# Gate products in float32r passes, modulation fetches two tiles forward, and a longer lag of the output products in the second attention of a fused block kernel

**Trace summary.** How to read it: one execution, slowest core, us unless ns; L and a number is a source line. 1 busy time by engine, 2 the same in 40 slices (tenths; PEclk the granted TensorE clock), 3 DMA queues, 4 the chain that set the end, 5 groups by cost and what they waited for, 6 DMA issues and landing times.

```text
span 3045.4 us, 48384 instructions
## 1 busy us (share of the span) xinstructions
PE 2888.4 (95%) x17661; PEld 2563.4 (84%) x17661; DVE 2266.8 (74%) x3936; ACT 1452.2 (48%) x2590; POOL 923.1 (30%) x532
## 2 busy tenths in 40 slices
PE   5998999998999999999999999899999999989998
PEld 3776678998998888888888788789999986889997
DVE  4776724999988787888788436569887676588886
ACT  3347533445983333333333434466554547565553
POOL 2430233675005454455555222131110240211110
PEclk9998999999999999999999999999999999999999
DMA  6720122555669999999999311036555330155561
GB/s 251 269 84 1 56 97 87 171 171 172 230 239 361 336 340 336 339 346 348 344 354 334 111 63 50 29 80 170 150 145 137 106 105 1 43 152 157 150 159 56
DMA packets 199650, 542.62 MB, mean 178 GB/s; under 512 B 18352, under 2 KB 75696, under 8 KB 195120
## 3 DMA queue, kind: packets, MB, share of 16 engines
q1 hardware_dynamic: 78048, 272.00, 25.8%
q0 software_dynamic: 50112, 159.47, 16.9%
q10 hardware_dynamic: 71312, 108.83, 10.6%
HBM read 500.40 MB, written 39.85 MB: 177 GB/s over the span
## 4 chain that ended last, share of the span: by engine, by line
PE 64%; DVE 14%; issue 11%; ACT 6%; DMA 2%; POOL 2%; ACTq 0%; POOLq 0%; DVEq 0%
PE ps L1462 17%; PE ps L1760 14%; PE ps L1399 9%; PE ps L1793 8%; PE ps L1129 7%; ACT arena L2256 2%; POOL w_lo L2730 2%; PE ps L1180 2%; PE ps L1511 2%; DMA arena<-w_modulation 1%; PE ps L1646 1%; PE ps L1531 1%; ACT arena L2284 1%; DVE arena L3141 1%; PE ps L1968 1%
## 5 line engine op out<-in xcount | busy, mean ns | idle before, releaser
L2730 POOL TENSOR_TENSOR w_lo<-ring,w_hi 128x1024 fp32r<-128x1024 f32 x164 | 425.3, 2598 | 942.7 <-ACT w_hi L911 942.6
L911 ACT ACTIVATE w_hi<-ring 128x1024 fp32r<-128x1024 f32 x364 | 381.5, 1054 | 430.4 <-PE ps L1462 212.9
L1462 PE MATMUL ps<-w_hi,arena_r 128*128 128x512 f32 x1536 | 425.4, 396 | 2.8 <-DVE arena_r L3246 2.8
L1399 PE MATMUL ps<-h_hi,w_hi 128*128 128x384 f32 x1024 | 354.2, 346 | 0.0
L1399 PE MATMUL ps<-h_lo,w_hi 128*128 128x384 f32 x1024 | 347.8, 340 | 0.0
L1462 PEld LDWEIGHTS ps<-w_hi,arena_r 128*128 128x128 f32 x1536 | 288.0, 188 | 70.5 <-issue 2.7
L1399 PE MATMUL ps<-h_hi,w_lo 128*128 128x384 f32 x1024 | 345.3, 337 | 0.0
L3229 DVE TENSOR_TENSOR w_lo<-ring,w_hi 128x1024 fp32r<-128x1024 f32 x188 | 228.1, 1221 | 133.7 <-ACT w_hi L911 132.7
L2743 POOL DMA_INDIRECT arena<-u_rows,arena x128 | 193.0, 1508 | 368.4 <-DVE arena L3216 347.2
L2743 POOL DMA_INDIRECT arena<-v_rows,arena x128 | 206.2, 1611 | 175.1 <-DVE arena L3222 145.2
L1462 PE MATMUL ps<-w_lo,arena_r 128*128 128x512 f32 x768 | 241.1, 396 | 0.0
(11 more groups left out here) (398 smaller groups left out, 7186.2 us busy)
## 6 DMA issues: line engine op xcount, KB each, us to landing
ring<-weight_stream SPq DMA_DIRECT2D x460, 512.0 KB, 4.4
gates<-arena ACTq DMA_DIRECT2D x12, 2048.0 KB, 7.2
arena<-gates ACTq DMA_DIRECT2D x31, 768.0 KB, 16.0
arena<-ffn_out SPq DMA_DIRECT2D x36, 512.0 KB, 4.1
arena<-w_modulation ACTq DMA_DIRECT2D x17, 1024.0 KB, 7.1
early_acts<-arena ACTq DMA_DIRECT2D x64, 192.0 KB, 2.9
arena<-early_acts ACTq DMA_DIRECT2D x32, 384.0 KB, 7.4
arena<-weight_stream SPq DMA_DIRECT2D x44, 256.0 KB, 3.1
```

The costliest lines, as they stand in the source:

```text
L911: act.activation(w_hi[:, s, :], ring[:, s, :], ACT.Copy).then_inc(hi_ready, 1)
L1399: last = pe.matmul(ps[:, bank, 0:ND], w, v, start=c == 0 and p == 0, stop=c == DC - 1 and p == 2)
L1462: last = pe.matmul(ps[:, Y_BANKS[b][half], :], a[u], w[v][:, half * BANK:(half + 1) * BANK], start=first and p == 0, stop=final and p == 2)
L2730: pool.tensor_tensor(w_lo[:, s, :], ring[:, s, :], w_hi[:, s, :], ALU.subtract)\
```

**Old kernel.**

| | us |
|---|---|
| median of 3 runs | 3040.06 |
| the profiled execution, its own time | 3047.47 |
| its span in the trace | 3045.4 |
| TensorE busy | 2888.4 (95%) |
| VectorE busy | 2266.8 (74%) |
| ScalarE busy | 1452.2 (48%) |
| GpSimd busy | 923.1 (30%) |
| TensorE's share of the chain that ended last | 64% |

**Computes.**

```python
# first block
mod = jnp.einsum('bd,dm->bm', jax.nn.silu(c), w_ada[l]) + b_ada[l]        # 6 x 1024 outputs
shift1, scale1, gate1, shift2, scale2, gate2 = jnp.split(mod[:, None, :], N_MOD, axis=-1)
h = rms_norm(x, g_norm1[l]) * (1 + scale1) + shift1
proj = jnp.einsum('bsd,dn->bsn', h, w_in[l])
q_sb, k_sb, v_sb, qk_ml, v_ml, o_ml, i_ml, f_ml = jnp.split(proj, cuts, axis=-1)   # i_ml, f_ml: 4 columns each
...
# second attention: 16 heads, query blocks of 128, chunk-causal
s = (jnp.einsum('bqhd,bkhd->bhqk', qn, k_nope)
     + jnp.einsum('bqhr,bkr->bhqk', qr, k_rope)).astype(jnp.float32) * scale
p = jax.nn.softmax(jnp.where(mask, s, -jnp.inf), axis=-1)
return jnp.einsum('bhqk,bkhd->bqhd', p.astype(v.dtype), v)
```

**Modification.** The gate weights are split once at the start (high part on ScalarE, low part on GpSimd), and the gate products become three float32r passes a chunk, 24 in all. The fetches of late modulation 0 and 1 are issued before ScalarE waits for the gates, and each later fetch stands two tiles further forward: that of t + 2 ahead of the copy of tile t. In the second attention `aTm` has six buffers instead of four, the output products come seven steps behind instead of five, and the copy of a finished head pair and the making of its low part move accordingly; the sixth buffer lies over the rotation table, so the zeroing of the buffers waits until the table has been used. Two semaphores of the first attention become one that counts to two.

```diff
+        gate_w = [view(24168 + 288 * p, DC, 36, dt=F32R) for p in range(2)]
...
-        aTm = view(21344, 4, 5, P)
+        AT_BUFS, OUT_LAG = 6, 7
+        aTm = [view(o, 5, P) for o in (21344, 21984, 22624, 23264, 23904, 2112)]
...
@@ tensor: input projection
             first_tiles("qk_sb", s_in1, part1)
+            pe.wait_ge(gate_w_parts, 2)
             for c in range(DC):
-                o = VEC["w_gates"] + 36 * c
-                for p in range(2):
-                    part = (h_hi, h_lo)[p][:, c, META:L].bitcast(F32)
-                    last = pe.matmul(ps[0:36, 4, :], vec[:, o:o + 36], part,
-                                     start=c == 0 and p == 0, stop=c == DC - 1 and p == 1)
+                h = h_hi[:, c, META:L], h_lo[:, c, META:L]
+                for p, (w, v) in enumerate(three(h, (gate_w[0][:, c, :], gate_w[1][:, c, :]))):
+                    last = pe.matmul(ps[0:36, 4, :], w, v, start=c == 0 and p == 0, stop=c == DC - 1 and p == 2)
             last.then_inc(gates_ready, 1)
@@ tensor: second attention
-                                         aTm[:, (u + e) % M_BUFS, k, :], start=k == 0, stop=k == b + 1)
+                                         aTm[(u + e) % AT_BUFS][:, k, :], start=k == 0, stop=k == b + 1)
...
-            for u in range(n + 4):
+            for u in range(n + OUT_LAG - 1):
...
-                if u >= 5 and u % 2:
-                    m_out(u - 5)
+                if u >= OUT_LAG and u % 2:
+                    m_out(u - OUT_LAG)
@@ scalar: start
+            act.wait_ge(const_in, 16)
+            act.activation(gate_w[0], vec[:, VEC["w_gates"]:VEC["w_gates"] + DC * 36].rearrange("p (a b) -> p a b", b=36),
+                           ACT.Copy).then_inc(gate_w_parts, 1)
             exp_log(act)
...
+            def fetch_late(k):
+                act.wait_ge(ada_done, max(4, k + 3))
+                act.dma_start(ada_late[:, k % 2], ada_d[:, 2 * DC + 2 * k:2 * DC + 2 * k + 2, :])\
+                    .then_inc(ada_late_in[k % 2], 16)
+
+            fetch_late(0)
+            fetch_late(1)
             act.wait_ge(gates_ready, 1)
...
                         if name == "v_sb":
-                            fetch_late(DC + t)
+                            fetch_late(DC + 2 + t)
                         continue
                     if name == "qk_sb":
-                        fetch_late(t)
-                    elif name == "qk_ml" and t < TB:
+                        fetch_late(t + 2)
+                    elif name == "qk_ml" and 2 <= t < TB:
                         fetch_late(DC + TB + t)
@@ scalar: second attention
-            for u in range(n + 5):
+            for u in range(n + OUT_LAG):
...
-                    if v >= M_BUFS:
-                        act.wait_ge(av_done, D_UNITS + v - 2)
-                    keep(aTm, v % M_BUFS, units[v][1], 5 + v % 2, m_bank(v), aT_kept)
+                    if v >= AT_BUFS:
+                        act.wait_ge(av_done, D_UNITS + v - 4)
+                    keep(aTm[v % AT_BUFS], units[v][1], 5 + v % 2, m_bank(v), aT_kept)
...
-                pair_done = u % (2 * TB) == TB and c >= 0
+                pair_done = u % (2 * TB) == TB + 2 and c >= 0
@@ gpsimd
+            pool.wait_ge(gate_w_parts, 1)
+            pool.tensor_tensor(gate_w[1], vec[:, VEC["w_gates"]:VEC["w_gates"] + DC * 36].rearrange("p (a b) -> p a b", b=36),
+                               gate_w[0], ALU.subtract).then_inc(gate_w_parts, 1)
             low_parts(0, TURN["experts_u"] + G_TURN)
...
-            pool.memset(aTm[:, :, 0, :], 0.0).then_inc(pads_zeroed, 1)
+            pool.wait_ge(rope_step, KR_ROPE + ROPE_STEPS * ROPE_TILES)
+            pool.wait_ge(kr_copied, 2)
+            for a in aTm:
+                last = pool.memset(a[:, 0, :], 0.0)
+            last.then_inc(pads_zeroed, 1)
@@ vector: second attention
-                if u >= 2 * TB and u % (2 * TB) == 6:
-                    c = u // (2 * TB) - 1
+                if u >= 4 * TB and u % (2 * TB) == 0:
+                    c = u // (2 * TB) - 2
                     low_part(dve, s_om, c, o_m[:, c, :], 0, parts=(om_hi, om_lo))
```

More of the change, by code:

```diff
@@ L576, in build @@
         gates_ready = sem("gates_ready")
+        gate_w_parts = sem("gate_w_parts")
         gates_taken = sem("gates_taken")
@@ L646, in build @@
         lam_step = sem("lam_step")
-        lam_sum = sem("lam_sum")
-        lam_exp = sem("lam_exp")
+        lam_exps = sem("lam_exps")
         meta_step = sem("meta_step")
@@ L1600, in _ @@
             pe.wait_ge(lam_step, 1)
-            pe.matmul(ps[:, 0, 0:2], ones, lam_p, start=True, stop=True).then_inc(lam_sum, 1)
+            pe.matmul(ps[:, 0, 0:2], ones, lam_p, start=True, stop=True).then_inc(lam_exps, 1)
             project(0)
@@ L1691, in d_out @@
                 last.then_inc(av_done, 1)
-            pe.wait_ge(lam_exp, 1)
+            pe.wait_ge(lam_exps, 2)
             pe.wait_ge(lam_step, 5)
@@ L2012, in _ @@
                 norm_square(act, n_in1, lambda c: xf[:, c, :], k)
-            act.wait_ge(const_in, 16)
             norm_root(act, n_in1, 0, 1.0 / D, 0)
@@ L2028, in _ @@
                 .then_inc(gates_taken, 1)
[L2029 to L2032, removed]
             for name, n in (("qk_sb", 8), ("v_sb", 4), ("qk_ml", 8), ("v_ml", 4), ("o_ml", 4)):
@@ L2398, in _, with keep @@
             value_copies(1)
-            act.wait_ge(lam_sum, 1)
-            act.activation(lam_e, ps[:, 0, 0:2], ACT.Exp).then_inc(lam_exp, 1)
+            act.wait_ge(lam_exps, 1)
+            act.activation(lam_e, ps[:, 0, 0:2], ACT.Exp).then_inc(lam_exps, 1)
             raw_copy(0)
             raw_copy(1)
-            def keep(dst, slot, b, bank, k, kept):
+            def keep(dst, b, bank, k, kept):
                 frames, meta = turned_at(bank, k, b)
-                act.activation(dst[:, slot, 1:b + 2, :], frames[:, 0:(b + 1) * P].rearrange("p (a b) -> p a b", b=P),
+                act.activation(dst[:, 1:b + 2, :], frames[:, 0:(b + 1) * P].rearrange("p (a b) -> p a b", b=P),
                                ACT.Copy).then_inc(kept, 1)
-                act.activation(dst[0:META, slot, 0, :], meta, ACT.Copy).then_inc(kept, 1)
+                act.activation(dst[0:META, 0, :], meta, ACT.Copy).then_inc(kept, 1)
             units = [(h, b) for h in range(DIFF_HEADS) for b in range(TB)]
@@ L2438, in _ @@
                     b = units[u - 2][1]
-                    keep(aT, u % 2, b, 6, D_SCORES[b], aT_kept)
+                    keep(aT[:, u % 2], b, 6, D_SCORES[b], aT_kept)
                 if u >= 3 and units[u - 3][1] == TB - 1:
@@ L3350, in _ @@
             dve.tensor_copy(mask_rows[:, P:P + CHUNK], cst("lowest", CHUNK)).then_inc(lam_step, 1)
-            dve.wait_ge(lam_exp, 1)
+            dve.wait_ge(lam_exps, 2)
             dve.scalar_tensor_tensor(neg_lam, lam_e[:, 1:2], LAM_INIT, lam_e[:, 0:1], ALU.subtract, ALU.subtract)\
```

**Outcome.** Faster: a run takes 0.55% less time than it did.

| | before | after |
|---|---|---|
| median of 16 runs, us | 3044.89 | 3029.01 |
| lowest and highest, us | 3038.33 to 3053.91 | 3023.75 to 3036.93 |
| ratio, with 95% interval | | 0.9945 (0.9937 to 0.9954) |
| span of the profiled execution, us | 3045.4 | 3030.9 |

The change makes the kernel faster by 0.55%, 16.7 us by the ratio. The first three runs of before, whose median of 3040.06 us stands ahead of the prediction, had come out 4.8 us lower than the 16.

The account below looks back on a forecast made before the run. The prediction took TensorE to bound both changed stretches, with small gaps in each. From 3040 us it took 4 us for the stretch up to the value products and 5 us for the second attention: 3031 us, range 3022 to 3040.

Parts of the forecast that it names:

- the likeliest class: Whole kernel: time within 0.5% of before, chance 0.81; faster by over 0.5% had 0.15, slower 0.04.
- Gate products in three passes: Gate products on TensorE: 24 float32r products at 0.232 us take 5.6 us instead of 13.87, 8.3 us less on the chain.
- Fetching forward seems to cost what earlier gates gave: Before the value products: they start near 102 us, a gain of 3 to 4 us, not 8.3.
- the 15.4 us: ScalarE's idle 15.37 us: fetching can start from about 52.2 instead of 67.5, moving the release of tile 7's copy forward.
- The half that held: Late modulation fetches: tile 7's copy now waits for product 7, two later, adding 11.9 us to its release.
- Second attention: Second attention on TensorE: 4 us over eight head pairs and 1 us at the end, sum 5 us less.
- most of the gap at a finished pair stays: Second attention: most of the 0.99 us wait for the finished pair's copy stays, as the copy moves two steps with the products.
- the waits for the kept transposes go: Second attention, TensorE: only the small waits for kept transposes go, estimated at 0.5 us a head pair.
- The term that was too small: Second attention: 0.5 us less a head pair, 4 us over eight pairs.
- The last step: End of the second attention: a held-back output product fills the last wait, 1 us less.
- The way to slower that was named: Weight loads and modulation fetches share DMA engines, late steps take 7 us, value products start about 109, attention gains nothing: 3044 us.

**Why the prediction was right in its time and wrong in its sum.**

The prediction was 3031 us (3022 to 3040) with 0.81 on within 0.5%. The measured 3029.01 us lies in the range, but the gain is 16.7 us (0.55%) where 9 was forecast, so the likeliest class was missed by a hair; the interval of the ratio, 0.9937 to 0.9954, reaches across the 0.5%. The time came out near because the start, 3040.06 us from three runs, was 4.8 us below the median of sixteen, and this hid most of the missing gain. That is luck.

The main cause of the measured gain: TensorE bounds both stages, and the change takes 8.2 us of gate products and about 7 us of the second attention off its path. The gate products alone measured 5.5 us less, the attention alone 3.3 and 8.8 us less in two runs, gates and attention together without the moved fetches 16.8 us less, the whole change 16.7 and 16.1 us. The sum of the parts timed alone, 9 to 14 us, stays somewhat below the whole; their intervals of about 3 us each way allow it. Taken the other way round the attention's part is worth more: with gates and fetches in place it took the median from 3039.01 to 3028.07 us on one chip, 10.9 us, where its stage is about 7 us shorter. Whether there is a small joint effect, and whether the two-valued wait in front of the value products has a share in it, stays open.

Gate products in three passes: right. 24 products at 0.232 us were to take 5.6 us; they took 5.56 instead of 13.87, directly on the chain.

"Fetching forward seems to cost what earlier gates gave": wrong, and this is the step that failed. I expected the value products near 102, a gain of 3 to 4 us in that stage. The sum moved the release of tile 7's copy 15.4 us forward, as far as the first fetch of the late modulation, and 11.9 us back for the two further products that the copy now waits for. The whole change was traced twice. The value products started at 98.25 in the first trace, 39.3 us behind the last gate product's start, and only 34.5 us behind it in the second.

The term that was wrong is the 15.4 us. In ScalarE's order only fetches 0 and 1 stand ahead of its wait for the gates. Fetches 2 and 3 stand behind it, and they left at 59.33 us, when the gates were done. From there the copy of tile 7 had six late products to wait for, 2 to 7; before, it had six as well, 0 to 5, from fetches that left at 67.54. The two stretches took 37.9 us (59.33 to 97.22) and 37.0 us (67.54 to 104.57), so the copy came earlier by the 8.2 us of the gates less 0.9 us. The gates' gain was not eaten: with the gate products alone changed, the value products started at 96.6.

The fetches 0 and 1 left at 48.75 us, not at 52.2, where ScalarE's idle time begins. With that number the prediction's sum would give 104.57 - 18.8 + 11.9 = 97.7, close to the 97.22 of the fetch ahead of the copy, but by chance: in the second trace of the same kernel they left at 49.92, the sum would give 98.9, and that fetch left at 93.60.

Before's wait of 4.6 us in front of the value products (4.7 in the prediction) is no fixed feature either. Over ten traces, of before, of the change, and of the change with parts left out, it was 0.7 to 5.9 us with either order of the fetches, and it was long where a weight split on GpSimd started just ahead of a modulation instruction on VectorE, which then took 3.42 us instead of 1.22.

The half that held: moving the fetches gives nothing. Alone they measured 1.0002 (0.9990 to 1.0015), and the change without them is as fast as with them (0.9945 both). The reason is the count above: two products more are done when the gates end (in the first trace 0.4 us behind), and the copy of tile 7 waits for two more. With the fetches where they were, and the other two pieces in, its fetch left 32.4 us behind the first pair after the gates; in the whole change, in its second trace, 32.2.

Second attention, 5 us forecast, 6.8 measured (mean of 116.3 us over five traces with lag five, 109.5 over five with lag seven). That most of the gap at a finished pair stays was right: 0.99 to 0.80 us, since the copy moved along with the products. That the waits for the kept transposes go was right too: a pair went from 13.61 to 12.91 us, 0.70 less where 0.5 of small waits was named. But 0.19 of it is the shorter wait for the copy, and that the rest met the estimate was partly luck: of a pair's 13.60 us before, 12.42 are busy and 0.99 the wait for the copy, so the rows left only 0.19 us of other waits to win. These went, and TensorE's busy time in the pair fell by a further 0.30 us, to 12.12. The waits of its weight loads for kept transposes fell beside it from 0.8 to 0.2 us, and with six buffers at the old lag both were back (12.43 and 0.8); that the one makes the other was not tried. The term that was too small is that of the pairs: eight at 0.70 us make 5.6 us where 4 was forecast, and leave 1.2 us at the ends where 1 was. With six buffers but the old lag a pair took 13.6 us again, so it is the later place of the output products, not the buffers, that gains. The last step, that a held-back output product fills the wait at the end, fits the trace: the last two groups of output products, 36 matmuls, run as one block of 2.20 us where before 1.5 us of transposes and waiting lay between the 16 and the 20; this was not tried by itself.

The way to slower that was named, with shared DMA engines, late steps stretched to 7 us each and value products starting at 109, did not happen: from product 2 to product 7 five steps took 27.9 us after (69.37 to 97.22), 5.6 each.

**What to carry to other kernels.**

- Where fetches and copies share the order of one engine, moving the fetches forward by two places makes each copy wait for two products more. Count the products between the last other wait in that engine's order (here that for the gates) and the copy: six in both orders here, so the earlier start of the first fetch gave nothing.
- A wait read from one trace may be one of two values. Where two engines compete, look at whether their starts lie within tenths of a microsecond of each other before putting such a wait into a sum, and take the starting time from more than three runs if the change is worth half a per cent.
- In a loop that TensorE bounds and in which the copy of a step's result comes just in time, a longer lag can pay through the small waits it removes; six buffers without it paid nothing here (13.6 us a pair, as before).

**What the runs showed of the hardware.**

- A `scalar_tensor_tensor` of 128x1024 float32 with two SBUF inputs took 1.22 us on VectorE alone and 3.42 us when GpSimd's `tensor_tensor` had started 0.18 us earlier; with the order reversed (0.04 us the other way) VectorE's kept its 1.22 us and two of GpSimd's took 5.81 us instead of 4.76. The Trainium skill, page "SBUF — State Buffer", section "SBUF: two separate sides", describes it: the port pair of the two engines is an exclusive lock, and "whichever [...] starts first gets the pair for the whole instruction; the other fully blocks". The traces agree: VectorE's instruction ends 1.08 us after GpSimd's does (85.01 against 83.93), about its own length.
- ScalarE's queue issued a DMA at 48.75 us while the engine's own earlier activations, until 52.3, were still to run. The end of an engine's busy time was not the earliest moment at which its queue could issue.
- A float32 product of 36 columns of weights against 512 tokens cost 0.87 us, a float32r one 0.232 us, both at a granted clock of 1.00: for one chunk three rounded passes (0.70 us) come out cheaper than the two plain ones (1.73 us).
